# Moving the last gate block of a hybrid SSM layer to the middle of the kernel, and the second branch's first half to its place

## The chip, the cores and the metric

One Trainium2 chip, all 8 cores, one launch. Each core computes 128 of the 1024 output rows. The metric is the device time of the slowest core, in microseconds (us).

## The reference

One layer over x (1024 x 1024, float32), cut to what matters here:

```python
u = layer_norm(x) * (1 + scale) + shift
z, xbc, dt_raw, sc_b, sc_c, sc_x, sc_g = split(u @ w_in)
xs, bm, cm = split(silu(causal_conv(xbc)))      # 2048 + 1024 + 1024 columns
y = ssd_scan(xs, dt, bm, cm) + d_skip * xs       # 8 groups of 256 columns
y = group_rms(y * silu(z)) * norm_w
y_a = y @ w_branch_a                             # (2048 x 1024)
y_b = (silu(sc_g) * sc_b * conv(sc_c * sc_x)) @ w_branch_b   # (1024 x 1024)
g_a, g_b = split(sigmoid(u @ w_gate + b_gate))   # four blocks of 512 columns
mixed = (g_a * y_a + g_b * y_b) @ w_out
out = layer_norm(alpha * x + gate * mixed) * ln_g + ln_b
```

## The kernel before

**Units.** Every weight matrix is cut into units of 128 x 1024 floats (512 KB). There are 104, numbered in the order in which TensorE (PE) multiplies them, and that order is written out by hand in `schedule()`. SyncE (SP) loads unit n in a loop over n (L443 to L470). For most units ScalarE (ACT) rounds the unit to `w_hi` (L497), GpSimd (POOL) subtracts to get `w_lo` (L662, four instructions a unit), and PE multiplies hi by hi, lo by hi and hi by lo (L1073 to L1075). Units of the jobs WB and WO are "whole": PE multiplies the raw floats (L1098), with no rounding and no subtraction.

**Rings.** `raw` has 3 slots, so the load of unit n waits until unit n - 3 has been subtracted by POOL or, if it was whole, multiplied by PE. From unit `tail` on, which is the unit of job WA 13, four more slots (`raw_tail`) lie where half of u was; their first loads wait for the end of P 23, the last that reads u's half. `w_hi` and `w_lo` have 5 slots: the rounding of unit n waits until PE has used the unit that was in its slot. All engines run their instructions in program order, so a wait holds what stands behind it.

**Jobs.** All engines walk the same list of jobs. P and Q i are the two halves of conv tile i (24 tiles, three for each of 8 groups); "tap", "conv", "T" i are its first tap on ACT, its other taps on VectorE (DVE) with the SiLU on ACT, and its transposes on PE. A, state, y, yT and rms g are the steps of group g's scan and norm; WA 2g and 2g + 1 are the products of group g with the two halves of w_branch_a; Z, SG, SB are blocks of the input projection; GT i is block i of the gates (4 units); C, SCC, SCX are windows with weights of their own ring `w_win`. WB 0 to 3 (2 units each) are the second branch, WB 0 and 1 for the first 512 columns; WO is the output projection; mix b combines WA 14 + b with the prepared `mb`, and mT b transposes the result for WO. Two PSUM banks `tb` and two banks `ow` are used in turn.

**ACT's part in the order.** When ACT comes to a job with units it first rounds ahead, up to four units past the job's last; for that it waits for each load in turn. Only then does it do the job's own work: e_s for A (L610), tanh for GT (L605), y_hi for yT (L622). The job ("hi", WA 13) lets it round WA 13's unit ahead of the SiLU of tile 23 (L567).

**SP's part.** In the loop over n, what else is loaded for n goes ahead of unit n: rows of w_mod (L397), windows (L437), and at the first unit of a GT job that block's bias (L448):

```python
if k == len(GT_ORDER) - 1:
    sp.wait_ge(gate_s, KT + 1)
elif k:
    wait_o_read(sp, ofill[("GT", GT_ORDER[k - 1])])
```

`bg_row` is one buffer for the biases of all GT jobs but the last in order (which has `bg_last`), so this wait is for DVE's addition of the block before (L942). In the list before the change the order of the blocks is GT 2, 3, 1, 0.

Of the kernel before, what the change touches and what calls it, by code (L numbers as in the profile page):

```python
# [21 lines left out]
P = 128  # L22
# [8 lines left out]
GROUPS = 8  # L31
# [49 lines left out]
def schedule():  # L81

    own = {
# [7 lines left out]
    }  # L91
    gate_mods = {5: (0,), 7: (1,), 8: (2,), 10: (3,), 11: (4,), 13: (5,), 14: (6,), 16: (7,), 17: (8,)}
    between = {16: [("qT", 0)], 19: [("gate", 0)], 22: [("qT", 1)]}
    jobs = [("first", 0), ("lo", ("P", 2, 0)), ("tap", 0), ("tap", 1),
# [3 lines left out]
    for i in range(3, 3 * GROUPS - 1):  # L98
        g, r = divmod(i, 3)
        jobs += [("P", i)] + (between.get(i, []) if r else [("A", g - 1)]) + [("Q", i), ("T", i - 1), ("tap", i)]  # L100
        jobs += own[i][0] + [("conv", i)] + own[i][1]
        jobs += [("mod", m) for m in gate_mods.get(i, ())] + [(("state", "y", "yT")[r], g - 1)]
        jobs += [("rms", g - 1)] if r == 2 else []

    i, g = 3 * GROUPS - 1, GROUPS - 1
    jobs += [("rms", g - 1), ("P", i), ("yT", g - 1), ("Q", i), ("tap", i), ("hi", ("WA", 2 * g - 1, 0)), ("conv", i),
             ("T", i - 1), ("WA", 2 * g - 2), ("GT", 0), ("T", i), ("WA", 2 * g - 1), ("A", g),
             ("state", g), ("WB", 0), ("y", g), ("WB", 1), ("yT", g), ("rms", g), ("WB", 2), ("WA", 2 * g), ("mix", 0),
             ("WB", 3), ("mT", 0), ("WA", 2 * g + 1), ("mix", 1), ("WO", 0), ("mT", 1), ("WO", 2), ("WO", 1), ("WO", 3)]
    return jobs  # L110


# [34 lines left out]
def build(nc, x, par_in, rows_in, w_mod, w_mod_gate, w_dt, w_units, w_windows, out):  # L147
# [213 lines left out]
    def wait_o_read(eng, o):  # L361

        eng.wait_ge(o_free[o % 2], o // 2 + 1)
# [24 lines left out]
    with nc.Block() as block:  # L388
# [3 lines left out]
        def _(sp):  # L392
# [68 lines left out]
            for n in range(2, n_units):  # L461
                for m in mod_at.get(n, []):
                    load_gate_mod(m)
                if n in gt_at:
                    load_gate_bias()
                if n == unit[("WO", 1)]:
                    wait_o_read(sp, ofill[("GT", 0)])
                    sp.dma_start(x_own[:], x[OWN:SEQ, :]).then_inc(x_own_in, 16)
                for job in win_at.get(n, []):
                    load_window(job)  # L470
                load_unit(n)
# [169 lines left out]
        def _(pool):  # L641
# [74 lines left out]
            g_.tensor_tensor(wdt[:, :, HEADS:2 * HEADS], wdt_raw[:], wdt[:, :, 0:HEADS], ALU.subtract).then_inc(wdt_lo_s, 1)  # L716
            am_at = {unit[("P", min(3 * g + 3, 3 * GROUPS - 1))]: g for g in range(GROUPS)}
            root_at = {unit[("WA", 2 * g)]: g for g in range(GROUPS - 2)}
            root_at[last_unit(("GT", 0))] = GROUPS - 2
            root_at[last_unit(("WB", 3))] = GROUPS - 1  # L720
            for n in range(2, n_units):
                if not lo_by_vector(n) and n not in whole_units:
                    split_lo(n)
# [2 lines left out]
                if n in am_at:  # L726

                    g = am_at[n]
# [11 lines left out]
        def _(dve):  # L740
# [119 lines left out]
            for job in jobs:  # L860
# [120 lines left out]
                elif kind == "WA":  # L981
                    g, b = divmod(i, 2)
                    h = slice(HALF * b, HALF * (b + 1))
                    if g == GROUPS - 1:
                        continue
                    wait_used(dve, job)
                    dve.wait_ge(y_rstd_s, g + 1)
                    if g:
                        wait_o_read(dve, ofill[("WA", i - 2)])
                        ins = v.scalar_tensor_tensor(out=ya[:, h], in0=ow[o % 2][:], scalar=y_rstd[:, g:g + 1],  # L990
                                                     in1=ya[:, h], op0=ALU.mult, op1=ALU.add)
                    else:
                        ins = v.tensor_scalar(ya[:, h], ow[o % 2][:], y_rstd[:, g:g + 1], None, ALU.mult)
                    ins.then_inc(o_free[o % 2], 1)
                elif kind == "mix":

                    job = ("WA", 2 * GROUPS - 2 + i)
                    o, h = ofill[job], slice(HALF * i, HALF * (i + 1))
                    wait_used(dve, job)
                    dve.wait_ge(y_rstd_s, GROUPS)  # L1000
                    v.scalar_tensor_tensor(out=mx[:, h], in0=ow[o % 2][:], scalar=y_rstd[:, GROUPS - 1:GROUPS],
                                           in1=tg[:, h], op0=ALU.mult, op1=ALU.mult).then_inc(o_free[o % 2], 1)
                    wait_o_read(dve, o)
                    dve.wait_ge(mb_s, 4 * i + 4)
                    v.tensor_tensor(mx[:, h], mx[:, h], mb[:, h], ALU.add).then_inc(mx_s, 1)
                elif kind == "WB":

                    b = i // 2
                    h = slice(HALF * b, HALF * (b + 1))
                    if i % 2 == 0:  # L1010
                        dve.wait_ge(tg_s, 4)
                        v.tensor_scalar(tg[:, h], tg[:, h], 1.0, None, ALU.add).then_inc(mb_s, 1)
                        wait_o_read(dve, ofill[("WA", 2 * GROUPS - 4 + b)])
                        dve.wait_ge(mb_s, 4 * b + 1)
                        v.tensor_tensor(ya[:, h], ya[:, h], tg[:, h], ALU.mult).then_inc(mb_s, 1)
                    else:
                        wait_used(dve, job)
                        v.scalar_tensor_tensor(out=mb[:, h], in0=tg[:, D + HALF * b:D + HALF * (b + 1)], scalar=1.0,
                                               in1=ow[o % 2][:], op0=ALU.add, op1=ALU.mult).then_inc(o_free[o % 2], 1)
                        wait_o_read(dve, o)  # L1020
                        dve.wait_ge(mb_s, 4 * b + 2)
                        v.tensor_tensor(mb[:, h], mb[:, h], ya[:, h], ALU.add).then_inc(mb_s, 2)
                elif kind == "qT":

                    wait_t(dve, t)
                    wait_o_read(dve, ofill[("SCX", 4 * i + 3)])
                    v.tensor_tensor(h_f[:, 4 * i:4 * i + 4, :].rearrange("p c n -> p (c n)"), tb[t % 2][:],
                                    v_sc[:, 4 * i:4 * i + 4, :].rearrange("p c n -> p (c n)"), ALU.mult
                                    ).then_inc(t_free[t % 2], 1)
                elif kind == "WO" and i % 2:  # L1030

                    b = i // 2
                    dve.wait_ge(x_own_in, 16)
                    wait_t_read(dve, tfill[("gate", 0)] + b)
                    for first, groups, before in ([(0, 2, 0)] if b == 0 else [(2, 1, 4), (3, 1, 7)]):
                        h = slice(QUARTER * first, QUARTER * (first + groups))
                        dve.wait_ge(last_s, max(first, 1))
                        v.scalar_tensor_tensor(out=res[:, h], in0=last_columns if first == 3 else ows[:, h], scalar=0.5, in1=acc_g[:, h],
                                               op0=ALU.mult, op1=ALU.mult).then_inc(fin_s, 1)
                        dve.wait_ge(fin_s, before + 1)  # L1040
                        v.scalar_tensor_tensor(out=res[:, h], in0=x_own[:, h], scalar=ALPHA, in1=res[:, h], op0=ALU.mult,
                                               op1=ALU.add).then_inc(fin_s, 1)
                        dve.wait_ge(fin_s, before + 2)
                        for k in range(first, first + groups):
                            v.bn_stats(stats_e[:, k, :], res[:, QUARTER * k:QUARTER * (k + 1)]).then_inc(fin_s, 1)
# [353 lines left out]
```

## Time and profile before

| what | value |
|---|---|
| median of 3 runs | 548.76 us (547.52 to 614.64) |
| the profiled execution | 550.98 us |
| its slowest core's span (core 5) | 549.1 us |
| spans of the 8 cores | 542.3 to 549.1 us |
| PE / DVE / ACT / POOL busy on core 5 | 514.5 / 261.9 / 231.7 / 298.0 us |
| moved by DMA on core 5 | 87.79 MB |

The span runs from a core's first to its last instruction; the time of the execution is 1.9 us more than the longest of them. All rows below are of core 5, in us from the start of its span.

### The profile page before, as it was taken

The numbers are of one execution on the slowest core, as the hardware profiler recorded it, in microseconds if no ns is written. First come the engines' busy times: TensorE is split into PE (matmuls) and PEld (weight loads), VectorE is DVE, ScalarE is ACT, GpSimd is POOL, SyncE is SP. The second block draws the span as 40 slices with busy tenths as digits, with TensorE's granted clock in tenths as the row PEclk, the third lists the DMA queues.
The fourth block names the chain that finished last, engine by engine and source line by source line (L and its number), as shares of the span: only waits on it lengthen the run. The fifth ranks groups of instructions, "written<-read, shape, count | busy, mean of one in ns | idle before, by whom it ended". The sixth has DMA issues, their size and how long they took to land.

```text
span 549.1 us, 6967 instructions; the slowest of 8 cores (542.3 to 549.1 us)
## 1 busy us (share of the span) xinstructions
PE 514.5 (94%) x2568; PEld 423.1 (77%) x2568; DVE 261.9 (48%) x403; ACT 231.7 (42%) x308; POOL 298.0 (54%) x427
## 2 busy tenths in 40 slices
PE   2389999999999999999989999999999999998984
PEld 0278688888878888888878888888878888887543
DVE  4788866234414254516523642365335416325625
ACT  0577676443254334633451436134614173253220
POOL 1564545864385759585680479056903685494410
PEclk9999999999999999999999999999999999999999
DMA  8998335745066442943571267134241452339791
GB/s 249 316 334 275 113 78 151 230 147 160 28 187 182 140 155 87 285 152 118 185 230 38 84 189 207 40 115 154 80 151 39 158 159 87 99 111 282 220 317 62
DMA packets 26341, 87.79 MB, mean 160 GB/s; under 512 B 2882, under 2 KB 3138, under 8 KB 26308
## 3 DMA queue, kind: packets, MB, share of 16 engines
q1 hardware_dynamic: 26308, 87.35, 51.4%
q8 instruction: 21, 0.34, 0.3%
q14 instruction: 12, 0.10, 0.1%
HBM read 86.81 MB, written 0.52 MB: 159 GB/s over the span
## 4 chain that ended last, share of the span: by engine, by line
PE 77%; DMA 8%; POOL 5%; DVE 4%; issue 3%; ACT 2%; SPq 1%; DVEq 0%; ACTq 0%; POOLq 0%
PE pair L1073 12%; PE pair L1075 12%; PE pair L1074 12%; PE ows L1220 8%; PE tbs L1275 4%; POOL w_lo L662 4%; PE ows L1073 4%; PE ows L1075 4%; PE ows L1074 4%; PE pair L1134 3%; DMA raw<-w_units 3%; PE tbs L1210 3%; DMA raw_tail<-w_units 3%; DMA xt<-x 3%; PE ows L1098 3%
## 5 line engine op out<-in xcount | busy, mean ns | idle before, releaser
L662 POOL TENSOR_TENSOR w_lo<-raw,w_hi 128x256 fp32r<-128x256 f32 x336 | 245.0, 765 | 176.4 <-ACT w_hi L497 176.2
L1073 PE MATMUL pair<-u,w_hi 128*128 128x512 f32 x352 | 139.7, 397 | 0.0
L1075 PE MATMUL pair<-u,w_lo 128*128 128x512 f32 x352 | 137.4, 390 | 0.0
L1074 PE MATMUL pair<-u,w_hi 128*128 128x512 f32 x352 | 137.2, 390 | 0.0
L497 ACT CAST w_hi<-raw 128x1024 fp32r<-128x1024 f32 x85 | 86.6, 1046 | 49.9 <-DMA raw<-w_units 49.6
L869 DVE SCALAR_TENSOR_TENSOR cv<-pair,par,cv 128x1023 f32<-128x1023 f32 (+2 forms) x72 | 92.0, 1279 | 25.5 <-ACT cv L558 23.8
L1075 PEld LDWEIGHTS pair<-u,w_lo 128*128 128x128 f32 x352 | 66.1, 188 | 13.9
L1073 PEld LDWEIGHTS pair<-u,w_hi 128*128 128x128 f32 x352 | 66.1, 188 | 13.3 <-issue 0.2
L1074 PEld LDWEIGHTS pair<-u,w_hi 128*128 128x128 f32 x352 | 66.2, 188 | 13.3 <-issue 0.2
L896 DVE TENSOR_TENSOR xw<-tbs,wdec 128x512 f32<-128x512 f32 x32 | 20.9, 687 | 95.3 <-PE tbs L1210 95.2
L567 ACT ACTIVATE cv<-cv 128x1024 f32<-128x1024 f32 x24 | 25.4, 1061 | 81.9 <-DVE cv L869 81.9
L558 ACT ACTIVATE cv<-pair,par 128x1024 f32<-128x1024 f32 x24 | 29.0, 1213 | 57.2 <-PE pair L1075 54.8
L1220 PE MATMUL ows<-u_win,w_win 128*128 128x132 f32 x384 | 46.5, 276 | 0.0
L1220 PEld LDWEIGHTS ows<-u_win,w_win 128*128 128x128 f32 x384 | 45.2, 190 | 0.5
L1073 PE MATMUL ows<-w_hi,u 128*128 128x512 f32 x96 | 38.4, 400 | 0.0
L1075 PE MATMUL ows<-w_hi,u 128*128 128x512 f32 x96 | 37.5, 390 | 0.0
L1074 PE MATMUL ows<-w_lo,u 128*128 128x512 f32 x96 | 37.4, 390 | 0.0
L990 DVE SCALAR_TENSOR_TENSOR ya<-ows,y_rstd,ya 128x512 f32<-128x512 f32 x12 | 9.0, 747 | 50.1 <-PE ows L1075 50.1
L1210 PE MATMUL tbs<-ident,cv 128*128 128x128 f32 x184 | 24.7, 273 | 3.4 <-ACT e_s L610 2.9
L1210 PEld LDWEIGHTS tbs<-ident,cv 128*128 128x128 f32 x184 | 21.4, 141 | 7.6 <-ACT e_s L610 3.6
L588 ACT COPY bt<-tbs 128x512 f32<-128x512 f32 (+1 forms) x16 | 7.8, 537 | 45.7 <-PE tbs L1210 45.7
L1275 PE MATMUL tbs<-xw,bt 128*128 128x256 f32 x112 | 25.5, 379 | 0.0
(187 smaller groups left out, 626.9 us busy)
## 6 DMA issues: line engine op xcount, KB each, us to landing
raw<-w_units SPq DMA_DIRECT2D x92, 512.0 KB, 4.3
w_win<-w_windows SPq DMA_DIRECT2D x24, 512.0 KB, 6.6
w_sc<-w_mod SPq DMA_DIRECT2D x16, 512.0 KB, 19.8
raw_tail<-w_units SPq DMA_DIRECT2D x12, 512.0 KB, 8.6
xt<-x SPq DMA_DIRECT2D x8, 512.0 KB, 10.2
wm<-w_mod_gate SPq DMA_DIRECT2D x8, 512.0 KB, 5.2
bg_row<-rows SPq DMA_DIRECT2D x3, 256.0 KB, 5.5
x_own<-x SPq DMA_DIRECT2D x1, 512.0 KB, 9.4
```

Of the source, the lines that this page charges most:

```text
L497: a_.copy(hi_unit(n), raw_unit(n)).then_inc(hi_done, 1)
L558: a_.activation(cv[:, i % CV, :], pair[i % 2][:], ACT.Identity, bias=par[:, CONV_B + ct:CONV_B + ct + 1], scale=par[:, 4 * ct + 3:4 * ct + ...
L567: a_.activation(cv[:, i % CV, :], cv[:, i % CV, :], ACT.Silu).then_inc(silu_s, 1)
L662: last = g_.tensor_tensor(lo_unit(n)[:, j, cs], raw_unit(n)[:, j, cs], hi_unit(n)[:, j, cs], ALU.subtract)
L869: v.scalar_tensor_tensor(out=tile[:, k:SEQ], in0=pair[i % 2][:, 0:SEQ - k], scalar=par[:, c4 + 3 - k:c4 + 4 - k], in1=tile[:, k:SEQ], op0= ...
L896: ins = v.tensor_tensor(xw[:, 4 * k:4 * k + 4, cols].rearrange("p c (h d) -> p c h d", h=2), bank[:].rearrange("p (c h d) -> p c h d", c=4 ...
L1073: mm(bank, s_hi, m_hi, start=start, stop=False)
L1074: mm(bank, s_hi, m_lo, start=False, stop=False)
L1075: return mm(bank, s_lo, m_hi, start=False, stop=stop)
L1210: last = tr(bank[:, P * c:P * (c + 1)], cv[:, i % CV, HALF * h + P * c:HALF * h + P * (c + 1)], ident[:])
L1220: last = mm(bank[:, 0:WIN], w_win[:, w % WIN_RING, P * k:P * (k + 1)], u_win[:, k, :], start=k == 0, stop=k == KT - 1)
L1275: mm(bank[:, 0:GW], bt[:, c, :], xw[:, c, :], start=c == 0, stop=c == CH - 2)
```

## The change

GT 0 leaves its place between WA 12 and T 23 and comes after conv 12 in group 4's first tile, behind GT 2 (tile 11). So the blocks' order becomes GT 2, 0, 3, 1, and GT 1 takes `bg_last`. WB 0 and WB 1 take the place of GT 0. The two additions that prepared `mb` at WB 1 and WB 3 become jobs ("mb", 0) and ("mb", 1) of their own, behind the WBs and, for the second, behind yT 7 and rms 7. The unit of WA 13, and so `tail`, goes from 85 to 89, and the WB units 85 to 88 now are in the ring of three. The total of units and the arithmetic stay the same.

```diff
-        12: ([("C", 4)], []), 13: ...
+        12: ([("C", 4)], [("GT", 0)]), 13: ...
...
     jobs += [("rms", g - 1), ("P", i), ("yT", g - 1), ("Q", i), ("tap", i), ("hi", ("WA", 2 * g - 1, 0)), ("conv", i),
-             ("T", i - 1), ("WA", 2 * g - 2), ("GT", 0), ("T", i), ("WA", 2 * g - 1), ("A", g),
-             ("state", g), ("WB", 0), ("y", g), ("WB", 1), ("yT", g), ("rms", g), ("WB", 2), ("WA", 2 * g), ("mix", 0),
-             ("WB", 3), ("mT", 0), ("WA", 2 * g + 1), ("mix", 1), ("WO", 0), ("mT", 1), ("WO", 2), ("WO", 1), ("WO", 3)]
+             ("T", i - 1), ("WA", 2 * g - 2), ("WB", 0), ("WB", 1), ("mb", 0), ("T", i), ("WA", 2 * g - 1), ("A", g),
+             ("state", g), ("WB", 2), ("y", g), ("WB", 3), ("yT", g), ("rms", g), ("mb", 1), ("WA", 2 * g), ("mix", 0),
+              ("mT", 0), ("WA", 2 * g + 1), ("mix", 1), ("WO", 0), ("mT", 1), ("WO", 2), ("WO", 1), ("WO", 3)]
...
                 if n == unit[("WO", 1)]:
-                    wait_o_read(sp, ofill[("GT", 0)])
+                    wait_used(sp, ("P", 3 * GROUPS - 1))
                     sp.dma_start(x_own[:], x[OWN:SEQ, :]).then_inc(x_own_in, 16)
...
-            root_at[last_unit(("GT", 0))] = GROUPS - 2
-            root_at[last_unit(("WB", 3))] = GROUPS - 1
+            root_at[last_unit(("WB", 0))] = GROUPS - 2
+            root_at[unit[("WA", 2 * GROUPS - 2)]] = GROUPS - 1
...
-                elif kind == "WB":
-                    b = i // 2
+                elif kind == "WB" and i % 2 == 0 or kind == "mb":
+                    b = i if kind == "mb" else i // 2
...
                     else:
+                        job = ("WB", 2 * b + 1)
+                        o = ofill[job]
                         wait_used(dve, job)
```

## Rows read from the trace of the kernel before

**Rows 1.** Page, part 1: busy us (share of the span) x instructions.
```profile
PE 514.5 (94%) x2568; PEld 423.1 (77%) x2568; DVE 261.9 (48%) x403; ACT 231.7 (42%) x308; POOL 298.0 (54%) x427
```

**Rows 2.** Waits of PE: total us, times, longest.
```profile
PE tbs L1210 <- ACT e_s L610: 2.9, 3, 1.6
```

**Rows 3.** Timeline of PE, middle: start, us, line, output<-inputs, count [idle before <-releaser].
```profile
270.40 0.39 PE L1075 MATMUL ows<-w_hi,u 128*128 128x512 f32 x1
...
282.23 0.60 PE L1210 MATMUL tbs<-ident,cv 128*128 128x128 f32 x4
284.38 0.66 PE L1210 MATMUL tbs<-ident,cv 128*128 128x128 f32 x4 [1.55 <-ACT e_s L610]
...
286.67 3.19 PE L1275 MATMUL tbs<-xw,bt 128*128 128x256 f32 x14
```

**Rows 4.** Timeline of ACT, middle.
```profile
271.34 2.94 ACT L497 CAST w_hi<-raw 128x1024 fp32r<-128x1024 f32 x3
...
281.37 1.05 ACT L497 CAST w_hi<-raw 128x1024 fp32r<-128x1024 f32 x1 [5.64 <-DMA raw<-w_units]
...
283.73 0.60 ACT L610 ACTIVATE e_s<-tbs 128x512 f32<-128x512 f32 x1
```

**Rows 5.** Timeline of DVE, middle.
```profile
270.83 0.69 DVE L942 TENSOR_TENSOR tz<-ows,bg_row 128x512 f32<-128x512 f32 x1 [0.48 <-PE ows L1075]
```

**Rows 6.** Timeline of SP's queue, middle.
```profile
260.03 0.33 SPq L410 DMA_DIRECT2D raw<-w_units  x1
...
275.43 14.14 SPq L410 DMA_DIRECT2D raw<-w_units  x5
```

**Rows 7.** DMA issues from 269 to 270 us: count, KB each, us to landing.
```profile
raw<-w_units SPq DMA_DIRECT2D x1, 512.0 KB, 3.2
```

**Rows 8.** Timeline of PE, tail.
```profile
493.71 0.39 PE L1073 MATMUL ows<-w_hi,u 128*128 128x512 f32 x1
...
499.91 1.09 PE L1210 MATMUL tbs<-ident,cv 128*128 128x128 f32 x8 [0.59 <-ACT cv L567]
501.91 0.47 PE L1073 MATMUL ows<-w_hi,y_hi 128*128 128x512 f32 x1 [0.91 <-POOL w_lo L662]
...
524.71 0.50 PE L1073 MATMUL ows<-w_hi,y_hi 128*128 128x512 f32 x1 [0.34 <-DVE mb L1018]
...
533.22 4.54 PE L1237 MATMUL ows<-raw_tail,m_f 128*128 128x512 f32 x12 [1.24 <-DMA raw_tail<-w_units]
...
541.04 1.03 PE L1237 MATMUL tbs<-raw,m_f 128*128 128x256 f32 x4
```

**Rows 9.** Chain that ended last, tail: start, us, engine, output, line, count.
```profile
507.25 3.44 PE ows L1098 x8
```

**Rows 10.** Timeline of ACT, tail.
```profile
497.85 1.05 ACT L497 CAST w_hi<-raw_tail 128x1024 fp32r<-128x1024 f32 x1 [4.05 <-DMA raw_tail<-w_units]
...
515.71 0.63 ACT L622 ACTIVATE y_hi<-tbs,par 128x128 fp32r<-128x128 f32 x2 [4.33 <-PE tbs L1290]
```

**Rows 11.** Timeline of SP's queue, tail.
```profile
491.64 3.14 SPq L410 DMA_DIRECT2D raw_tail<-w_units  x4
```

**Rows 12.** Timeline of DVE, tail.
```profile
516.87 0.60 DVE L977 SCALAR_TENSOR_TENSOR y_lo<-tbs,par,y_hi 128x128 fp32r<-128x128 f32 x2
...
520.54 0.75 DVE L1001 SCALAR_TENSOR_TENSOR mx<-ows,y_rstd,tg 128x512 f32<-128x512 f32 x1 [1.93 <-PE ows L1075]
521.32 1.14 DVE L1005 TENSOR_TENSOR mx<-mx,mb 128x512 f32<-128x512 f32 x1
```

**Rows 13.** Timeline of POOL, tail.
```profile
519.81 3.24 POOL L662 TENSOR_TENSOR w_lo<-raw_tail,w_hi 128x256 fp32r<-128x256 f32 x4 [1.96 <-ACT w_hi L497]
```

**Rows 14.** Stretches: us, busy us (x count) by engine, PEclk, DMA share, GB/s.
```profile
546.00:547.00 1.00, 0.00 (x0) 0.00 (x0) 0.58 (x1) 0.00 (x0) 0.00 (x0) 0.89 0.20 76
```

**Rows 15.** Timeline of PE, start.
```profile
29.62 1.22 PE L1134 MATMUL pair<-u,w_hi 128*128 128x512 f32 x2 [2.16 <-ACT u L518]
...
34.85 0.62 PE L1134 MATMUL pair<-u,w_hi 128*128 128x512 f32 x2
```

More of the change, by code:

```diff
@@ L1005, in _ @@
                     v.tensor_tensor(mx[:, h], mx[:, h], mb[:, h], ALU.add).then_inc(mx_s, 1)
-                elif kind == "WB":
-                    b = i // 2
+                elif kind == "WB" and i % 2 == 0 or kind == "mb":
+                    b = i if kind == "mb" else i // 2
                     h = slice(HALF * b, HALF * (b + 1))
-                    if i % 2 == 0:
+                    if kind == "WB":
                         dve.wait_ge(tg_s, 4)
```

2 rows, old and new, of the table own are left out of this document.

## The prediction

> **What bounds the kernel now.** I read the page's busy times first: PE is busy for 514.5 of 549.1 us, no other engine for more than 298 [rows 1]. Then the list of PE's waits: of the idle rest, most lies ahead of the first steady matmuls near 30 us and behind the last matmul at 542.07 (541.04 + 1.03, [rows 8]). In between PE waits for e_s for 2.9 us in three places [rows 2], one of them the 1.55 us ahead of T 11 at 284.38 [rows 3], and in the tail four times: 0.59, 0.91, 0.34 and 1.24 us [rows 8], 3.1 us together. So PE is the bound and an order of jobs can win at most these few microseconds; what it can lose is not bounded so. The same matmuls are issued before and after, so I ask of each engine's list only: which wait now comes earlier than its event. For that I followed SP, ACT and PE through the two places in the timelines.
>
> **The change part by part.** All times are of the profiled execution (550.98 us; 2.2 us above the median of 548.76, so the differences are added to the median).
>
> *1. GT 0's work.* From 493.71 to 499.32 [rows 8], about 5.5 us of PE, leaves the tail and is added in the middle: sum zero. POOL's 16 subtractions for it move too. In the middle the four units' splits stood ready for other units anyway (the numbering 45 to 48 is the same depth of ring), so they cost nothing if their loads come in time. That cover fails:
>
> *2. The bias load of GT 0 on SP's queue.* SP issues it just ahead of unit 45, and because the buffer is shared it waits for DVE's addition of GT 2, done at 270.83 + 0.69 = 271.52 [rows 5]. Before, unit 45 was issued at 260.03 [rows 6]. Queued behind the new wait on SP are a window, unit 45, then 46 and 47, which all had free slots already. They go out together from 271.5 on, five transfers of 2.25 MB; with about 0.4 us an issue (a plain one took 0.33, [rows 6]) unit 45 goes at 272.4. Its landing: one alone took 3.2 us [rows 7]; the one issued at 275.43 behind two others landed by 281.37, 5.9 us [rows 4, 6]; the first of a burst in the tail took 6.2 us (491.64 to 497.85, [rows 10, 11]). I take 6.1, since this is a burst, so 278.5 in place of the rounding's start at 271.34 [rows 4]. Who waits: ACT, which must round 45 to 48 before it does e_s for group 3. From the first of these roundings to the issue of unit 48 it is 275.43 - 271.34 = 4.1 us (round, subtract; [rows 4, 6]), so unit 48 goes at 282.6. It has little ahead of it now: between 3.2 and 5.9, I take 4.2, so 286.8. From the rounding of 48 at 281.37 to PE's T 11 at 284.38 it is 3.0 us [rows 3, 4] (rounding, a table load, e_s). So T 11's second half starts at 289.8 and not at 284.38: **+5.4 us**. With the fast ends (5.2 and 3.2) it is +3.5, with the slow ones (7.5 and 5.9) +8.5. PE has nothing else in that stretch, and since it is the bound everywhere behind it, nothing gives it back. Behind it, GT 0 needs unit 48's split 6 us after T 11 resumes; it is there 4 us after.
>
> The Trainium skill (DMA: Bandwidth & Descriptors, Anatomy of one DMA) says that any semaphore wait of a DMA is held by the sequencer that issues it, ahead of dispatch, and that the DMA engines don't wait. If a wait were held by the transfer alone, units 45 to 47 would pass the bias and this item and the next would be nothing, leaving the sum of item 4 alone; with the wait on the sequencer they stand in full. The trace agrees with the page: SP's issue of unit 48 itself is recorded only at 275.43, when the subtraction that frees its slot ends, and not earlier [rows 6].
>
> *3. TensorE's clock.* PE will stand idle from 282.83 (282.23 + 0.60, [rows 3]) to 289.8, 7.0 us. After the last matmul the granted clock was 1.00 until about 546.8 (0.89 in the stretch 546 to 547, so 0.2 of it at half, [rows 14]), 4.7 us after 542.07. So an idle time of 7 us ends at the lower of the two levels, 1.2 GHz. What it costs to come back: at the start of the kernel a pair of matmuls took 1.22 us at 29.62 and the same pair 0.62 at 34.85 [rows 15], so about 5 us of work went at half speed, 2.4 us lost. I take **+2.4**. The bounds are 0 (no fall, if the wait is under 4.7 us) and 4 (nothing in the trace shows a longer return; I take 1.5 us more for the transposes and windows that stand first here).
>
> The Trainium skill (TensorE: Matmul & The Clock Gate, What's actually happening) has the throttled state as the default that activity lifts; by that every idle time long enough is paid twice, once idle and once slow, and the sum is 13 us; without it, 10.6.
>
> *4. The tail.* Both orders have WA 12's end at 493.71 before the change's clock (all of the middle's shift left out). Then PE does WB 0: a WB job takes 3.44 us [rows 9], its first unit 1.72, so unit 85 is multiplied at 495.4. Only now may SP issue unit 88 (ring of three, whole unit 85 in its slot); **unit 89, WA 13's, stands behind it in SP's queue**, though its own slot has been free since the end of P 23, where it went at 491.64 before [rows 11]. It goes at 495.8 and lands, second in a burst whose first took 6.2 [rows 10, 11], after 6.7, at 502.5. WB 1's second unit waits for 88 on the way. ACT has the rounding of WA 13 ahead of the SiLU of tile 23, so T 23 comes 499.91 - 497.85 = 2.06 after the landing, at 504.6, and WA 13 comes 501.91 - 497.85 = 4.06 after it, at 506.6 [rows 8, 10]. WA 13 was at 501.91: 4.7 us later, with WB 0 and WB 1 done.
>
> From WA 13 to the last matmul's end it was 542.07 - 501.91 = 40.2. Off go WB 0 and 1, 2 x 3.44 = 6.9, and the waits of 0.34 (mb is ready early) and 1.24 us (the last WO units' slots come free earlier, since the WB units are used earlier): 31.7 left. On come the waits that WB 2 and WB 3 had covered: WA 14 now follows yT 7 at once and waits for y_hi and y_lo, 0.63 + 0.60 and a hand-over, 1.3 us [rows 10, 12]; mT 0 follows WA 14 at once and waits for mix 0's two steps, 0.75 + 1.14, 1.9 us [rows 12]; WA 15 then waits for its subtraction of 3.24 us, which POOL starts only after group 7's root [rows 13], 0.3 more. That is 35.2, so the end is at 506.6 + 35.2 = 541.8, against 542.07. The tail is as long as before though GT 0's 5.5 us have left it: **+5.2 us** of new idle time, net. Bounds: 3, if 89 lands after 4.5 us; 8, if the burst is slow as well for 88 and the last WO units still wait.
>
> DVE's and ACT's moved steps (two additions, one tanh) are in idle time of their engines. The load of x_own waits for P 23 now, long past: nothing.
>
> Sum: 0 + 5.4 + 2.4 + 5.2 = 13.0; 548.76 + 13.0 = 561.8.
>
> **The rivals.** (a) *The clock stays up*, because the stall in the middle is short of 5 us: 3.5 to 5 and 5.2 of the tail, about 558.5. For it: one load alone lands in 3.2 us [rows 7]. Against: five go out together. (b) *The clock falls in the tail too*: PE is idle there about 1.6, 2.4 and 1.0 us between short pieces from 499 to 507, and if that is enough, another 2.4 to 3: 564.6. Against: each piece is shorter than 4.7 us. (c) *Only the tail costs*: the middle's loads are caught up, so that e_s is hardly later; 548.76 + 5.2 = 554. It would need SP not to be held, or the bias's wait to be met before 262. (d) *Not slower*: WA 13's load is not what the tail waits for. Its price decides there: if unit 88 and 89 land within 3.2 us of issue, T 23 starts at 501.1 at the latest, behind WB 1 without a gap, and then the 5.5 us of GT 0 are really gone from the tail, the 1.24 and 0.34 too. With the middle hidden by the same fast loads (raw 45 landing in 3.2 saves 2.9 and unit 48 another 1 of the 5.4, and no fall of the clock) the whole comes to between -3 and +2: at the best 545.7, if all 3.1 us of waits in the tail go. It decides from a landing of about 3.5 us in a burst, and the one burst in the rows took 6.2. (e) *The change doesn't do what it says*, for instance the bank of GT 2 is freed before its unit numbers come up: the wait is on the count of DVE's addition, and in the list nothing stands between, so this is (c) again.
>
> **How the numbers follow.** Forecast 0.60 (561.8, own range 558.5 to 565), (a) 0.13, (b) 0.10, (c) 0.09, (d) 0.08 with (e). The range that holds 8 in 10 reaches down to (c)'s upper part and up past (b): 555 to 566. A measurement of this kernel tells about 2% from no change, that is 559.7. Of the forecast's 0.60 some 0.47 lies above it, of (a) 0.04, all of (b): slower 0.61; faster by 2% would be 537.8, which no case gives: 0.01; the rest, 0.38, within.
>
> **What would show each step.** In the trace after: SP's bias load in the middle starts when DVE's addition of GT 2 ends and unit 45's load within 1 us of it (item 2); ACT's rounding of 45 waits some 7 us for DMA; PE waits for e_s ahead of T 11 for 6 to 8 us in place of 1.55; behind it the granted clock is under 1.00 for 3 to 6 us (item 3). In the tail: PE waits for unit 88's load, T 23 for the SiLU, and WA 14, mT 0 and WA 15 each for what is named above; the 1.24 us wait is gone (item 4). I am wrong if the loads 45 to 47 go out before DVE's addition, or if ACT does e_s without waiting for unit 48, or if 89 lands before WB 1 is done.

## The result and the profile after

The changed kernel took 568.99 us (median of 5 runs, 567.45 to 569.50), the kernel before 547.83. The two medians are 21.2 us apart. The ratio on record, over the runs in the fast state alone, is 1.0361, 95% interval 1.0332 to 1.0391, which makes 19.8 us (18.2 to 21.4). The forecast was 13.0 us slower, 561.8 with a range of 555 to 566, so the time lies above the range. The direction, and where PE waits, came as forecast; two sizes, and the clock in the tail, did not.

The page's first lines answer to [rows 1]. PE's busy time rose by 6 us for the same 2568 matmuls, which is already a sign of the clock, since a matmul is longer at the lower level. The second line is PEclk in 40 equal slices.

```profile
PE 520.5 (92%) x2568; PEld 427.8 (75%) x2568; DVE 263.4 (46%) x403; ACT 231.6 (41%) x308; POOL 299.1 (53%) x427
...
PEclk9999999999999999999959999999999999999988
```

The page shows core 3, span 567.1 us. Its list of PE's waits (total us, times, longest) answers to [rows 2]:

```profile
PE tbs L1212 <- ACT e_s L610: 7.0, 2, 6.1
PE tbs L1212 <- DVE y_lo L977: 4.4, 1, 4.4
...
PE tbs L1320 <- DVE mx L1005: 2.1, 1, 2.1
PE tbs L1212 <- ACT cv L567: 1.5, 1, 1.5
PE ows L1075 <- issue: 1.5, 1, 1.5
PE ows L1075 <- POOL w_lo L662: 1.3, 1, 1.3
PE ows L1100 <- DMA raw<-w_units: 1.3, 1, 1.3
```

**The middle.** SP's queue, to be laid beside [rows 6]:

```profile
241.14 8.95 SPq L410 DMA_DIRECT2D raw<-w_units  x3
269.90 0.33 SPq L448 DMA_DIRECT2D bg_row<-rows  x1
270.27 0.43 SPq L437 DMA_DIRECT2D w_win<-w_windows  x1
270.75 13.16 SPq L410 DMA_DIRECT2D raw<-w_units  x4
```

DVE's addition of GT 2 starts at 269.18 and takes 0.69 here. SP stands from 250.09 to 269.90 and then issues the bias, the window and unit 45 within 0.85 us. So the wait is where the forecast had it, held on SP with everything behind it. The Trainium skill (DMA: Bandwidth & Descriptors, Anatomy of one DMA) has the sequencer that issues a DMA hold its semaphore wait, and the trace agrees. ACT, beside [rows 4]; in brackets the idle time before and what ended it:

```profile
279.66 1.05 ACT L497 CAST w_hi<-raw 128x1024 fp32r<-128x1024 f32 x1 [9.87 <-DMA raw<-w_units]
...
289.26 1.04 ACT L497 CAST w_hi<-raw 128x1024 fp32r<-128x1024 f32 x1 [4.62 <-DMA raw<-w_units]
290.32 1.28 ACT L610 ACT_TABLE_LOAD   x1
291.61 0.60 ACT L610 ACTIVATE e_s<-tbs 128x512 f32<-128x512 f32 x1
```

Unit 45 was issued at 270.75 and rounded from 279.66: landed in 8.9 us, not 6.1. And PE, beside [rows 3]:

```profile
280.35 0.39 PE L1077 MATMUL pair<-u,w_lo 128*128 128x512 f32 x1
285.10 1.09 PE L1212 MATMUL tbs<-ident,cv 128*128 128x128 f32 x4 [4.37 <-DVE y_lo L977]
292.26 1.12 PE L1212 MATMUL tbs<-ident,cv 128*128 128x128 f32 x4 [6.08 <-ACT e_s L610]
293.17 3.61 PE L1222 MATMUL ows<-u_win,w_win 128*128 128x132 f32 x16
296.54 0.48 PE L1075 MATMUL ows<-w_hi,u 128*128 128x512 f32 x1
...
302.10 3.19 PE L1277 MATMUL tbs<-xw,bt 128*128 128x256 f32 x14
```

PE stands twice, 10.4 us in all. The forecast had one stretch of 7.0: it had not named that y_hi for group 3 (L622) stands behind the same roundings on ACT, so that T 11's first half waits too. That splits the idle time and does not add to it. The clock fell some 2 us after PE's last matmul there (280.35 + 0.39 = 280.74; 0.65 over 282 to 285 puts the fall near 282.9). By stretches (the columns: us, busy us and count of PE, PEld, DVE, ACT, POOL, then PEclk, DMA share, GB/s):

```profile
282.00:285.00 3.00, 0.00 (x0) 0.00 (x0) 0.61 (x2) 2.48 (x6) 3.00 (x6) 0.65 0.00 0
285.00:288.00 3.00, 1.09 (x4) 0.72 (x4) 0.69 (x1) 0.00 (x0) 3.00 (x5) 0.50 0.77 162
...
296.00:298.00 2.00, 2.00 (x11) 1.75 (x10) 1.03 (x3) 0.00 (x0) 1.09 (x2) 0.87 1.02 365
298.00:300.00 2.00, 2.00 (x10) 1.67 (x9) 1.93 (x4) 0.31 (x1) 0.00 (x0) 1.00 1.03 422
```

**The tail.** SP's queue, beside [rows 11]:

```profile
494.76 16.73 SPq L410 DMA_DIRECT2D raw<-w_units  x3
511.54 2.60 SPq L410 DMA_DIRECT2D raw_tail<-w_units  x4
```

The last issue of the first row is unit 88's, at 511.17, when the first unit of WB 0 had been multiplied; unit 89, the first of `raw_tail`, goes out right behind it, as forecast. ACT rounded unit 89 from 517.29, so it landed in 5.75 us, not in 6.7. PE, beside [rows 8]:

```profile
509.26 5.31 PE L1100 MATMUL ows<-raw,h_f 128*128 128x512 f32 x12
515.88 1.96 PE L1100 MATMUL ows<-raw,h_f 128*128 128x512 f32 x4 [1.30 <-DMA raw<-w_units]
519.35 1.09 PE L1212 MATMUL tbs<-ident,cv 128*128 128x128 f32 x8 [1.52 <-ACT cv L567]
521.79 0.74 PE L1075 MATMUL ows<-w_hi,y_hi 128*128 128x512 f32 x1 [1.35 <-POOL w_lo L662]
...
525.28 3.18 PE L1277 MATMUL tbs<-xw,bt 128*128 128x256 f32 x14
...
538.58 0.47 PE L1075 MATMUL ows<-w_hi,y_hi 128*128 128x512 f32 x1 [1.48 <-issue]
...
542.27 1.07 PE L1320 MATMUL tbs<-ident,mx 128*128 128x128 f32 x4 [2.06 <-DVE mx L1005]
543.00 0.78 PE L1075 MATMUL ows<-w_hi,y_hi 128*128 128x512 f32 x1
...
545.71 3.60 PE L1100 MATMUL ows<-raw_tail,m_f 128*128 128x512 f32 x8
```

On this core every wait that the forecast put here is here, ahead of WB 1's second unit, T 23, WA 13, WA 14 and mT 0, 7.7 us in all; WA 15 did not wait. So it is on cores 0, 4 and 7. On the other four WB 1 did not wait, and one longer wait, of 2.7 to 3.2 us, stood ahead of T 23 (on core 1 with 0.9 ahead of WA 13). The old 1.24 us ahead of WO is gone. From WA 13's first matmul to the first of state 7's it is 525.28 - 521.79 = 3.49 us for the eight matmuls that took 503.85 - 501.91 = 1.94 before [rows 8]; WA 15's six took 545.71 - 543.00 = 2.71. The first of state 7's matmuls before, and PEclk after, which says why:

```profile
503.85 3.18 PE L1275 MATMUL tbs<-xw,bt 128*128 128x256 f32 x14
...
522.00:524.00 2.00, 2.00 (x5) 1.56 (x6) 0.00 (x0) 0.00 (x0) 0.00 (x0) 0.50 1.04 422
...
542.00:544.00 2.00, 1.73 (x7) 1.56 (x7) 0.13 (x1) 0.59 (x1) 0.71 (x1) 0.57 0.77 293
```

The two falls are there on all eight cores; so is the one in the middle.

**All cores.** The trace has every core. PE's idle time in the two places, in us, and how much later its last matmul ended than on the same core of the kernel before:

```
core                 0     1     2     3     4     5     6     7   median
middle, before      0.3   0.0   0.0   0.6   0.4   1.6   0.3   0.0    0.3
middle, after       9.2   7.6   6.3  10.4   7.5   6.4   6.1   9.1    7.6
tail, before        1.9   1.5   2.1   0.7   1.5   3.1   1.0   1.4    1.5
tail, after         8.0   7.1   6.7   7.7   8.0   6.6   6.2   7.9    7.4
last matmul later  21.6  16.7  16.9  24.8  20.4  14.4  18.0  21.2   19.2
```

In the experiments I use two lengths, each a median of the cores: the middle from T 10's transposes to T 12's, and the tail from T 22's transposes to the last matmul's end. Before: 35.3 and 48.9 us. After: 50.7 and 53.4. GT 0's work is 5.5 us, so the middle lost 15.4 - 5.5 = 9.9 and the tail 4.5 + 5.5 = 10.0.

### The profile page after: what moved, and what is told of

Same layout as the page of the kernel before. It is cut to its first block, busy times and chain, and to the rows that moved or that the text cites. A ratio compares the mean times of both kernels' runs of the same rounds, so it can differ in the third digit from the quotient of the medians.

```text
span 567.1 us, 6967 instructions; the slowest of 8 cores (561.3 to 567.1 us)
## 1 busy us (share of the span) xinstructions
PE 520.5 (92%) x2568; PEld 427.8 (75%) x2568; DVE 263.4 (46%) x403; ACT 231.6 (41%) x308; POOL 299.1 (53%) x427
## 4 chain that ended last, share of the span: by engine, by line
PE 84%; DMA 6%; DVE 3%; POOL 2%; ACT 1%; issue 1%; SPq 1%; DVEq 0%; ACTq 0%
PE pair L1075 13%; PE pair L1077 13%; PE pair L1076 13%; PE ows L1222 8%; PE ows L1075 5%; PE ows L1077 5%; PE ows L1076 5%; PE tbs L1277 4%; DMA raw<-w_units 4%; PE tbs L1212 3%; PE pair L1136 3%; PE ows L1100 2%; DMA xt<-x 2%; POOL w_lo L662 2%; PE pair L1143 1%
## 5 line engine op out<-in xcount | busy, mean ns | idle before, releaser
L662 POOL TENSOR_TENSOR w_lo<-raw,w_hi 128x256 fp32r<-128x256 f32 x344 | 252.2, 768 | 187.5 <-ACT w_hi L497 187.3
L497 ACT CAST w_hi<-raw 128x1024 fp32r<-128x1024 f32 x87 | 88.4, 1043 | 59.6 <-DMA raw<-w_units 59.4
L1222 PE MATMUL ows<-u_win,w_win 128*128 128x132 f32 x384 | 48.1, 282 | 0.0
L1222 PEld LDWEIGHTS ows<-u_win,w_win 128*128 128x128 f32 x384 | 46.9, 196 | 0.5
```

What stands on the lines that cost most here:

```text
L497: a_.copy(hi_unit(n), raw_unit(n)).then_inc(hi_done, 1)
L662: last = g_.tensor_tensor(lo_unit(n)[:, j, cs], raw_unit(n)[:, j, cs], hi_unit(n)[:, j, cs], ALU.subtract)
L1222: last = mm(bank[:, 0:WIN], w_win[:, w % WIN_RING, P * k:P * (k + 1)], u_win[:, k, :], start=k == 0, stop=k == KT - 1)
```

## The experiments

Theory 1 is the account that follows from the forecast and the trace: SP's wait for the bias and PE's clock behind it in the middle, SP's order of units 88 and 89 and the lost cover of WA 14 and mix 0 in the tail. Its first rival was that the loss is one of density, the units of the middle coming too close for the loads whatever the order. Times are ratios to the kernel before on the same chip.

**The bias issued four units later, so that its wait is long met.**

```diff
-            gt_at = {unit[("GT", b)]: b for b in GT_ORDER}
+            gt_at = {unit[("GT", b)] + (4 if b == 0 else 0): b for b in GT_ORDER}
```

> The changed kernel, but SP loads GT 0's bias four units later in its queue (at unit 49, with P 13), so that the wait for the addition of GT 2 no longer stands ahead of units 45 to 48. Nothing else differs. Theory 1 (the bias's wait on SP makes the whole loss in the middle: 10.4 us of idle PE on the slowest core in place of about 0.6, and 2.5 us of slow clock behind it): about 12 us faster than the changed kernel's 569.0, so 555.5 to 558.5; units 45 to 47 are issued from 260 on as before, PE's wait for y_lo is gone and the one for e_s is under 1.6 us. Theory 2 (the middle is too dense in units for POOL and the rings once GT 0 stands behind GT 2, wait or no wait): the gain is under 6 us, 563 or more, and PE waits for w_lo in GT 0. Theory 3 (the loss is mostly the tail's): under 4 us.

Measured: 558.55 us, 1.0172 [1.0146, 1.0199], 10.4 us less than the changed kernel. Unit 45 goes out early again, T 11 runs as before the change (core 4):

```profile
281.59 0.60 PE L1212 MATMUL tbs<-ident,cv 128*128 128x128 f32 x4
282.76 0.66 PE L1212 MATMUL tbs<-ident,cv 128*128 128x128 f32 x4 [0.57 <-ACT e_s L610]
```

The clock stays at 1.00 there on every core, and the middle takes 40.5 us: 5.2 more than before, about GT 0's own work of 5.5. Density costs nothing; that rival falls.

**The wait kept, but units 45 to 47 ahead of the window and the bias.**

```diff
+                if n == unit[("GT", 0)]:
+                    wait_o_read(sp, ofill[("GT", 2)])
...
+                if n == unit[("GT", 0)] + 3:
+                    load_window(("C", 4))
+                    load_gate_bias()
```

> The changed kernel with the same wait of SP ahead of unit 45, but when it is over SP issues units 45, 46 and 47 first and the window and the bias behind them. It asks why unit 45 landed 8.9 us after its issue where I had 6.1. If transfers are served in the order of issue, unit 45 has nothing ahead and lands 3.2 to 4 us after its issue, which is 0.8 us earlier too: e_s and the end come 5 us earlier, about 564. If all that are in flight share the engines, unit 45 still takes 6.5 to 8, and the kernel is at 567 to 569.

Measured: 567.14 us, 1.0331 [1.0294, 1.0368], overlapping the changed kernel's interval. In the trace unit 45 lands 3.2 to 3.4 us after its issue on cores 0, 5 and 6, 4.1 on core 2 and 5.4 to 5.9 on the other four, in place of 7.1 to 8.9; the middle takes 47.7 in place of 50.7. Some of it comes back: unit 48 now lands in 3.9 to 6.5 us, in place of 3.1 to 5.7. So the burst's order is part of the loss and the wait itself is most of it. By time alone this run is inconclusive.

**PE kept busy in the middle** with 14 and 22 matmuls whose results nobody reads, ahead of T 11's halves.

```diff
+                        if i == 11:
+                            if h == 0:
+                                wait_o_read(pe, o - 2)
+                            for _ in range((14, 22)[h]):
+                                mm(ow[o % 2][:], u2[:, 0, 0, 0:P], u2[:, 0, 0, 0:HALF], start=True, stop=True)
```

> The changed kernel with 14 and 22 extra matmuls of 512 columns on PE ahead of the two halves of T 11, into the bank that the window C 4 overwrites next (3.2 and 5.0 us of work inside the waits of 4.4 and 6.1 us); the output doesn't change. If the granted clock falls because PE is idle and costs what I said, the clock stays at 1.00 near 285 to 297 and the kernel is 2 to 3 us faster than the changed one, about 566.5. If the fall costs nothing (what follows is hidden) or comes from something other than idleness: 569, or later by what the extra matmuls overrun.

Measured: 568.26 us, 1.0341 [1.0314, 1.0368]. The clock stayed at 1.00 on all cores (core 3):

```profile
284.00:288.00 4.00, 3.98 (x20) 3.13 (x19) 0.97 (x3) 0.35 (x1) 4.00 (x7) 1.00 0.73 229
288.00:292.00 4.00, 3.35 (x21) 2.65 (x21) 0.64 (x2) 3.97 (x5) 3.26 (x5) 1.00 1.03 345
```

From T 11's second half to state 3 it took 7.7 us, against 9.5 to 10.7 in the changed kernel: 1.8 to 3.0 less, the forecast's term. The middle as a whole takes 48.9 us in place of 50.7. The time shows about 1 us of it (0.7 by the medians, 1.1 by the ratios), less than the intervals can tell. The mean span of the eight cores, over the runs that the ratios are taken from, is 561.9 us in place of 563.4, but in the profiled run the clock also fell less often in the tail (not at all on cores 5 and 6), so this gain is not the middle's alone. On the cores with the shorter waits the extra matmuls ran past the end of the wait (core 1 came to T 11's second half at 287.99, without them at 287.60), which takes some back. So the term is shown in the trace; in the time it is not.

**SP issues WA 13's unit ahead of unit 88.**

```diff
-            for n in range(2, n_units):
+            wa = unit[("WA", 2 * GROUPS - 3)]
+            for n in [*range(2, wa - 1), wa, wa - 1, *range(wa + 1, n_units)]:
```

> The changed kernel, but in the tail SP issues unit 89 (WA 13) ahead of unit 88 (the last of WB 1), so WA 13's load is not behind the wait for unit 85 to be multiplied. If that queue order is what holds T 23 and WA 13: WA 13's load goes out at the end of P 23, some 4 us earlier, the SiLU of tile 23 is done before WB 1 ends, the waits ahead of T 23 (1.5) and WA 13 (1.35) go and the clock stays up in the tail, 4 to 6 us faster in all, about 564; a wait for unit 88 of about 1.3 us stays. Rival: the burst is limited by bandwidth, so unit 88 lands later by what 89 lands earlier and WB 1 waits instead: within 1.5 us of 569.

Measured: 565.46 us, 1.0290 [1.0261, 1.0318], 3.5 less than the changed kernel by the medians and 3.9 by the ratios. The tail went from 53.4 to 48.9 us. The waits ahead of T 23 and WA 13 are gone, and with them the first fall of the clock. The second, behind the waits ahead of WA 14 and mT 0, stays on six cores; on cores 2 and 6 the clock does not fall in the tail, though they have the same two waits of 1.5 and 2.1 us.

**The bias late and WA 13's unit first**, both edits above together.

> Both changes of SP's order together: GT 0's bias at unit 49, and unit 89 (WA 13) issued ahead of unit 88. If the middle and the tail are independent the gains add: 10.4 and 3.9 us off 569.0, about 554.7 (553.5 to 556). If one cover hid the other, it is nearer to the better one alone, 558.

Measured: 554.28 us, 1.0112 [1.0088, 1.0137]: the gains add, as expected.

**WA 15 put ahead of mT 0, to cover mix 0**, on top of both.

```diff
-              ("mT", 0), ("WA", 2 * g + 1), ("mix", 1), ...
+              ("WA", 2 * g + 1), ("mT", 0), ("mix", 1), ...
...
-            root_at[unit[("WA", 2 * GROUPS - 2)]] = GROUPS - 1
+            root_at[unit[("WA", 2 * GROUPS - 1)]] = GROUPS - 1
```

> As the kernel with both queue changes, and WA 15 is multiplied ahead of mT 0, with POOL taking WA 15's subtraction ahead of group 7's root. Theory: mT 0's wait of 2.06 us for mix 0 is the cover that WB 3 had given; WA 15's 1.5 us take its place and the second fall of the clock near 536 to 542 goes with it: 2.5 to 3.5 us less, about 551.7. Rival: WA 15 then waits for its own subtraction or bank and mix 0 is only later: within 1 us of the kernel without it.

Measured: 551.58 us, 1.0060 [1.0038, 1.0082], as expected. The tail takes 46.2 us, and no core's clock falls in it. The wait ahead of WA 14 stays (core 1):

```profile
522.53 0.47 PE L1076 MATMUL ows<-w_hi,y_hi 128*128 128x512 f32 x1 [1.48 <-issue]
```

**The wait alone, put into the kernel before**, where GT 0 stays in the tail. The line stands at the unit that has GT 0's bias in the changed kernel, so ahead of unit 45; the expectation's words place it one unit later than it is.

```diff
+                if n == unit[("P", 12)] + 1:
+                    wait_o_read(sp, ofill[("GT", 2)])
```

> The kernel BEFORE with one line more: SP waits for the addition of GT 2 ahead of unit 46's window and load (unit 45, its window and its rows of w_mod have gone out). No gate block is moved and no bias is loaded there. It asks whether the wait alone, without the moved work, makes the middle's loss. Units 46 and 47 land some 6 us after 271.5, ACT rounds them late and reaches unit 48 and e_s late: 558 to 560 if theory 1 holds in full; but with 45 in time its subtraction ends early and unit 48 can be issued with 46 and 47, so e_s comes sooner than in the changed kernel: 3 to 6 us, 552 to 555, is what I expect. Theory 2 (density): no change, 549.

Measured: 558.48 us, 1.0182 [1.0161, 1.0203], some 10 us more than the kernel before, and not the few microseconds expected, since the wait holds unit 45 too. This one line gives the whole loss of the middle (35.3 to 45.1 us) with both of PE's waits at T 11 (core 6), while the tail stays as it was:

```profile
284.59 1.09 PE L1212 MATMUL tbs<-ident,cv 128*128 128x128 f32 x4 [5.18 <-DVE y_lo L979]
288.81 1.11 PE L1212 MATMUL tbs<-ident,cv 128*128 128x128 f32 x4 [3.14 <-ACT e_s L612]
```

**Unit 88 in the tail's slots as well**, on top of the version with WA 15 first.

```diff
-    tail = unit[("WA", 2 * GROUPS - 3)]
+    tail = unit[("WA", 2 * GROUPS - 3)] - 1
```

> As the one before, and the four raw_tail slots begin at unit 88 and not at 89, so that unit 88 needn't wait until unit 85 is multiplied; 89 is still issued first. The last wait of WB 1 (0.2 to 2.3 us) goes, what is left in the tail is the 1.5 us ahead of WA 14 and perhaps 1 us ahead of WA 13. Expected 549 to 551, level with the kernel before; below 547 only if some wait of the kernel before had no successor.

Measured: 549.40 us (12 runs), 1.0027 [1.0015, 1.0039]. The wait ahead of WB 1's second unit is gone, and the tail takes 45.1 us. The kernel is still 0.3% above the one before.

**PE kept busy in the tail**, on top of the late bias: 10, 5, 5 and 8 extra matmuls ahead of T 23, WA 13, WA 14 and mT 0. And **WB 2 and WB 3 split**, their second units behind y and behind yT, to cover WA 14's wait, on top of the best version. Both ran on a chip where the kernel before takes 555.5 us and where, in every trace taken, the granted clock dips to 0.81 for 4 to 15 us at a time; so did the kernels of the next experiment. Only ratios are compared.

```diff
+            def fill(count):
+                for _ in range(count):
+                    mm(pair[0][:, 0:HALF], strict_r[:], am_hi[:].rearrange("p h l -> p (h l)"), start=True, stop=True)
```

```diff
-             ("state", g), ("WB", 2), ("y", g), ("WB", 3), ("yT", g), ("rms", g), ...
+             ("state", g), ("WB", 2), ("y", g), ("wb", 2), ("WB", 3), ("yT", g), ("wb", 3), ("rms", g), ...
```

> The kernel with only the bias moved (558.6, 1.0172 of the kernel before), with extra matmuls on PE in the tail's waits: 10 ahead of T 23, 5 ahead of WA 13, 5 ahead of WA 14, 8 ahead of mT 0, each of 512 columns into a free bank (2.3, 1.1, 1.1 and 1.8 us of work at full rate, about as long as the waits); the output doesn't change. Theory: the granted clock falls twice in the tail (near 506 to 514 and near 528 to 534) because PE is idle there, and each fall costs 1.5 to 2 us: the clock stays at 1.00 to the last matmul and the kernel is 2 to 3.5 us faster, about 555.5. Rival: the waits end when they end and what runs slowly is hidden by them, so that the price of the clock is nothing: 558 to 559.5.

> As the kernel with unit 88 in the tail slots (1.0027 of the kernel before), and WB 2 and WB 3 are cut into their units and spread: one unit between state 7 and y 7, two between y 7 and yT 7, one between yT 7 and WA 14. If the 1.48 us ahead of WA 14 is cover that was lost, it goes and the two gaps ahead of it stay closed (1.7 us against 1.6 and 3.4 against 2.7): 1.3 us less, 548, 0.998 to 1.001 of the kernel before. Rival: one unit is too short between state 7 and y 7 or WA 14's wait, and half of it comes back: 1.001 to 1.003.

Measured: 1.0096 [1.0067, 1.0124] for the first, against 1.0172 for the late bias without the extra matmuls, but that is from another chip; the next experiment has both on one. The second: 1.0017 [0.9990, 1.0043]. WA 14's 1.48 us are gone and the kernel is level with the one before and with the version that it builds on. So with its covers restored the changed order is as fast as the old one, and no faster.

**The late bias, without and with the extra matmuls in the tail, on one chip**: two of the kernels above again, unchanged.

> The kernel with only the bias moved, once more, beside the one with the tail kept busy, since that one ran on a chip where the kernel before took 7 us longer and dips of the clock to 0.81 stood in all traces. Expected again 1.0172 (1.015 to 1.020) of the kernel before.

> The kernel with the tail kept busy, on the same chip and beside the same runs as the one without the extra matmuls. If the falls of the clock in the tail cost 2 to 4.5 us, this one is at 1.010 to 1.014 of the kernel before and the two differ by more than their intervals; if they cost nothing, both are at 1.017. In the trace WB 1, WA 13, state 7 and WA 15 then take the time that they took in the kernel before.

Measured: 1.0158 [1.0133, 1.0183] without, 1.0145 [1.0123, 1.0168] with. WA 13 and the start of WB 2 on core 3, without:

```profile
516.00:520.00 4.00, 4.00 (x13) 3.13 (x12) 0.75 (x1) 1.04 (x1) 0.00 (x0) 0.57 0.99 356
```

and with:

```profile
516.00:520.00 4.00, 4.00 (x19) 3.16 (x18) 1.01 (x4) 3.52 (x4) 0.74 (x2) 1.00 0.80 303
```

With them no core has a stretch at 0.50 in the tail, and the tail takes 50.95 us in place of 52.6. The end time shows 0.1% in this pair, and 0.6% when the earlier run with the extra matmuls, on the same chip, stands in. The mean span of the eight cores, over this pair's runs, is 557.3 us without and 555.4 with. So the fall is certain and its price of some 2 us is read from the traces and the cores' spans; in the time of the slowest core its size stays open.

## Why the prediction was wrong

**Item 1, GT 0's work costs nothing by itself: right.** With the bias late the middle grew by 5.2 us for 5.5 us of work.

**Item 2, the wait on SP: right in mechanism, too small in size.** It is the wait alone (it makes the middle's loss in the kernel before too, and without it the loss is gone). The term that failed is unit 45's landing, 6.1 us forecast: over the cores it took 7.1 to 8.9, median 8.1. Unit 48's went the other way: 5.7 on core 3, but 3.1 to 3.3 on five cores, median 3.3, in place of 4.2. And core 5, from which I took the idle time to be replaced, had 1.55 us of it where the median core had 0.3. That is 2.0 - 0.9 + 1.3 = 2.4 us; PE's idle time on the median core grew by 7.3, 1.9 more than the 5.4 forecast. Core 3's DMA after the issues, by stretches:

```profile
270.00:272.00 2.00, 2.00 (x11) 1.65 (x10) 1.07 (x1) 0.00 (x0) 0.00 (x0) 1.00 0.00 0
272.00:274.00 2.00, 2.00 (x11) 1.65 (x10) 0.00 (x0) 0.00 (x0) 0.00 (x0) 1.00 0.58 87
274.00:276.00 2.00, 2.00 (x10) 1.66 (x9) 0.00 (x0) 0.00 (x0) 0.00 (x0) 1.00 1.02 88
276.00:278.00 2.00, 2.00 (x10) 1.65 (x9) 0.00 (x0) 0.00 (x0) 0.00 (x0) 1.00 0.81 329
278.00:280.00 2.00, 2.00 (x11) 1.65 (x10) 0.00 (x0) 0.34 (x1) 0.00 (x0) 1.00 1.03 422
```

From 272.4 to about 276.5 little more than 88 GB/s was moved, for most of that time with busy DMA engines; only then the rate rose to 329 and 422. Every core has such a stage at about 100 GB/s, 2 to 4 us long. What stands first in the burst is the bias, and in the kernel with the wait alone, whose burst has no bias, the same stretches of core 3 read:

```profile
272.00:274.00 2.00, 2.00 (x10) 1.66 (x9) 0.00 (x0) 0.00 (x0) 0.00 (x0) 1.00 0.58 154
274.00:276.00 2.00, 2.00 (x10) 1.67 (x9) 0.00 (x0) 0.00 (x0) 0.00 (x0) 1.00 0.91 293
```

So I had counted the bias by its 256 KB; it costs by its time on the engines. Not all of the 8.9 us is the bias: unit 45 took 4.2 to 6.9 us from issue to rounding on the cores of the kernel with the wait alone. The spread between cores there is the start, and it is part of the 8.9 too. SP issued from 269.90 on core 3 and from 268.94 on core 5; on core 3 nothing moved until 272.4, as the first row above shows, while core 5 moved its first packet after 0.9 us:

```profile
270.00:272.00 2.00, 2.00 (x10) 1.65 (x10) 0.11 (x1) 0.00 (x0) 0.00 (x0) 1.00 0.92 127
```

In the kernel with the wait alone the four cores with such a late start needed 6.4 to 6.9 us for unit 45, the four others 4.2 to 4.3. The changed kernel took 8.1 to 8.9 with a late start (cores 0, 3, 4 and 7) and 7.1 to 7.2 on cores 2, 5 and 6; by these the bias is worth about 1.8 to 2.9 us. Core 1 fits neither group: it started early and took 8.1. Why some cores start late stays open.

**Item 3, the clock in the middle: right in the trace.** Forecast 2.4 us; the stretch from T 11's second half to state 3 is 1.8 to 3.0 us longer than with PE kept busy.

**Item 4, the tail: right in its waits, wrong in its net.** The new waits are 7.7 us on core 3, 7.4 on the median core; the forecast's working has 8.5 (1.6 ahead of WB 1's second unit, 2.4 ahead of T 23, 1.0 ahead of WA 13, 1.3, 1.9 and 0.3). But the tail lost 10.0, not 5.2. Two steps failed. First, the base: I took core 5's tail, where the old waits are 3.1 us, the most of the eight cores; the median is 1.5. A change that moves the waits replaces the old ones whatever they were, so the slowest core of one execution had the least to lose: its last matmul came 14.4 us later, near the 13.0 worked out on it, and the median core's 19.2. Second, the clock fell twice: 3.49 - 1.94 = 1.55 us at WA 13, 2.71 - 6 x 0.23 = 1.33 at WA 15 (at full clock such matmuls start 0.23 us apart), and 0.73 - 0.44 = 0.29 at mT 0 (mT 1's four transposes took 0.44), 3.2 us on core 3. That is rival (b), which I gave 0.10 on the argument that each piece is shorter than 4.7 us. That argument is the step that failed, and the sum of item 4 had the clock's cost at nothing because of it. The 4.7 us too were core 5's alone. On core 3 of the same execution the last matmul ended at 535.25, and the clock fell 2.5 us later (0.86 here puts it at 537.7); on core 7 it was 5.1:

```profile
537.00:538.00 1.00, 0.00 (x0) 0.00 (x0) 1.00 (x3) 0.26 (x1) 0.00 (x0) 0.86 0.00 0
```

So 4.7 us was never a time that the clock is sure to bear. In the tail of the changed kernel it fell behind three pieces of 1.2 to 2.0 us with bursts of 1 to 2 us between them (cores 0, 3, 4 and 7), and behind one of 2.7 to 3.2 us (cores 1, 2, 5 and 6). The Trainium skill (TensorE: Matmul & The Clock Gate, A second HAM failure mode: psum-queue depth-cycling) tells of a kernel whose many small idle times between groups of matmuls throttle the clock again and again. The trace agrees for the first four cores, and by it rival (b) deserved far more than 0.10. It was not certain either, since the same two waits ahead of WA 14 and mT 0 led to a fall on six cores and to none on two when WA 13's unit went first.

Rival (a) fell with the clock's fall, rival (c) with the middle's 10 us. Rival (d) fell too: WA 13's load is what the tail waits for, since issuing it first shortened the tail by 4.5 us.

Counted up by medians of the cores: middle 7.3 us of idle time and some 2.6 of clock, tail 5.9 and (core 3) 3.2, together 19.0; the two lengths say 19.9, and the runs 19.8 by their ratio and 21.2 by their medians. Up to some 2 us are not placed.

## What to carry to other kernels

When an edit puts a wait into an in-order queue of loads, list what is queued behind it and ask since when each could have gone: here a one-line wait for a 256 KB bias that nobody needed yet held a weight load by some 10 us (on core 5 from 260.03 [rows 6] to 269.79) and cost 10 us, and issuing the bias four units later gave all of it back. Take the base of such a sum from the typical core, not from the slowest one of the profiled execution; and read a time such as the 4.7 us on every core before an argument rests on it. And look at idle pieces that lie close together as one: in this tail three of 1.2 to 2.0 us did what one of 2.7 us did.

## What was not expected of the hardware

The granted clock fell in the tail although no idle piece there was over 2.1 us on core 3, while behind the last matmul of the kernel before it stood at 1.00 for 4.7 us on core 5 [rows 14], and for 2.5 to 5.1 us over the cores. A 256 KB bias broadcast to all partitions kept the DMA engines busy at about 100 GB/s, a quarter of the rate of the weight units behind it. And on one of the chips the clock in the records dips to 0.81, between the two levels, in all four traces taken there. Of the kernel before there is no trace from that chip; its cores' mean clock was 0.97 to 0.99 there, and 0.99 or more elsewhere.
